# Half-sized weight buffers with a planned eviction, a gather ring of seven rows, and gate rows computed at each use

## The edit

The ring has seven places, counted on through all blocks. The two weight buffers of 2 MiB become eight of 1 MiB, each for half a chunk; a half that still lies in a buffer is not loaded again, and the plan evicts the one whose next use is farthest, out of those that the last half used is not among. Chunks read by columns are laid out in HBM so that a half is a half of the columns. The two held gate rows are gone: g1 is made inside each project stage, g2 once per block at the end of the side work, both into h_tile. One modulation side buffer moves into the last weight half. The scratch for descriptors of dynamic DMA is set to 4096.

```diff
-RING = 8
+RING = 7
...
-    BUFS = 2
+    HALVES = 8
...
+    def place_halves(self):
...
+        held, landed, n = [None] * self.HALVES, [0] * self.HALVES, 0
+        for r in readers:
...
+            there = [b for b in range(self.HALVES) if held[b] is not None and
+                     (weights[held[b]].source, weights[held[b]].h) == (r.source, r.h)]
+            if there:
+                r.buf = there[0]
+            else:
+                empty = [b for b in range(self.HALVES) if held[b] is None and (b < self.HALVES - 1 or n >= side_done)]
+                old = [b for b in range(self.HALVES) if held[b] is not None and held[b] <= n - 2]
+                r.buf = empty[0] if empty else max(old, key=lambda b: (again[held[b]], -held[b]))
+                r.before = None if empty else weights[held[r.buf]]
+                r.after_side = bool(empty) and r.buf == self.HALVES - 1
+                r.loads = True
+                landed[r.buf] += 16
+                self.loads.append(r)
+            r.landed = landed[r.buf]
+            held[r.buf] = n
+            n += 1
...
-        return alone(p.gate_row(0, G2)) + written(stages | {"s": select}, SELECT_WITH_EVEN, 0.7) + written(stages, EVEN_LEFT)
+        return written(stages | {"s": select}, SELECT_WITH_EVEN, 0.7) + written(stages, EVEN_LEFT)
...
+    p.beside(0, 0, [lambda: second(select), lambda: ffn_prep(0, 1), lambda: alone(p.gate_row(0))])
+    p.beside(0, 1, [lambda: even(2), lambda: ffn_prep(0, 2), lambda: alone(p.gate_row(0))])
...
+    p.beside(1, 3, [lambda: alone(p.gate_row(1))])
...
-        g1_row = sb("g1_row", [P, D])
-        g2_row = sb("g2_row", [P, D])
...
-        weights = sb("weights", [P, Plan.BUFS, KD, COLS])
+        weights = sb("weights", [P, Plan.HALVES, KD // 2 * COLS])
...
+                old = c.before
+                if c.after_side:
+
+                    sp.wait_ge(side_used, 8 * len(plan.units))
+                if old and old.tile:
+
+                    sp.wait_ge(full[old.tile.bank], old.tile.full_after[old.part])
+                elif old:
+
+                    sp.wait_ge(half_used, old.used)
+                sp.dma_start(weights[:, c.buf, :], A["chunks"][c.source, :, c.h * 2048:(c.h + 1) * 2048]).then_inc(landed[c.buf], 16)
...
-                    k = n % RING
+                    k = (base + n) % RING
...
             def project(s):
+                evacuate(h_tile, s.row, tile_ap(s.row, 1024), "row_ready")
...
-                step(dve.tensor_tensor(h_tile, tile_ap(t, 1024), g1_row[:], ALU.mult))
+                step(dve.tensor_tensor(h_tile, tile_ap(t, 1024), h_tile, ALU.mult))
...
             def project(s):
+                pe.wait_ge(S["mod_ready"], s.mods)
+                claim(s.row)
+                rows(tile_of(s.row), lambda k: mod[:, s.layer, G1, k:k + 1], True, True).then_inc(full[s.row.bank], 1)
...
-    nc = bacc.Bacc("TRN2", target_bir_lowering=False, num_devices=1)
+    nc = bacc.Bacc("TRN2", target_bir_lowering=False, num_devices=1, dynamic_dma_scratch_size=4096)
```

More of the change, by code:

```diff
@@ L76, in __init__ @@
         self.parts, self.bank = parts, None
[L79 to L84, removed]
+class Half:
+    def __init__(self, source, h):
+        self.source, self.h, self.buf, self.landed, self.loads, self.before = source, h, None, None, False, None
+        self.tile, self.part, self.used, self.after_side = None, None, None, False
+class Keys:
+    def __init__(self, cols, after, place):
+        self.cols, self.after, self.place, self.landed = cols, after, place, None
 class Unit:
@@ L106, in claim, with read @@
         self.claims.setdefault(phase, []).extend(tiles)
[L108 to L111, removed]
+    def read(self, held, first, last, tile=None, part=0):
+        self.needs.setdefault(first, []).append(held)
+        self.dones.setdefault(last, []).append(held)
+        held.tile, held.part = tile, part
 class Plan:
     DUOS = 3
-    BUFS = 2
+    HALVES = 8
     FIRST = 8
@@ L123, in __init__ @@
     def __init__(self):
-        self.chunks = []
+        self.loads = []
         self.units = []
@@ L134, in tile, with chunk @@
         return Tile(parts)
[L136 to L143, removed]
+    def chunk(self, source):
+        return [Half(source, 0), Half(source, 1)]
     def place(self):
@@ L155, in place @@
                 n += 1
[L156 to L170, removed]
+        self.place_halves()
@@ new lines, in place_halves @@
+    def place_halves(self):
+        readers, used = [], 0
+        for s, phase in self.order:
+            for held in s.needs.get(phase, ()):
+                readers.append(held)
+            if s.kind == "side":
+                side_done = sum(isinstance(r, Half) for r in readers)
+            for held in s.dones.get(phase, ()):
+                if isinstance(held, Half) and held.tile is None:
+                    used += 1
+                    held.used = used
+        weights = [r for r in readers if isinstance(r, Half)]
+        again, coming = [], {}
+        for n in range(len(weights) - 1, -1, -1):
+            what = (weights[n].source, weights[n].h)
+            again.append(coming.get(what, len(weights) + 1))
+            coming[what] = n
+        again.reverse()
+        held, landed, n = [None] * self.HALVES, [0] * self.HALVES, 0
+        for r in readers:
+            if isinstance(r, Keys):
+                self.keys_loaded[r.place] += 16
+                r.landed = self.keys_loaded[r.place]
+                self.loads.append(r)
+                continue
+            there = [b for b in range(self.HALVES) if held[b] is not None and
[10 more added lines that the diff above has]
+                landed[r.buf] += 16
+                self.loads.append(r)
+            r.landed = landed[r.buf]
+            held[r.buf] = n
+            n += 1
@@ L208, in side, with gate_row @@
         return sums, turned
-    def gate_row(self, layer, sec):
-        s = Stage("gate_row", layer=layer, which=sec, cost=(2,))
+    def gate_row(self, layer):
+        s = Stage("gate_row", layer=layer, cost=(2,))
         s.tile = self.tile()
         s.claim(0, s.tile)
-        s.mods = self.mod_counts[layer, sec]
-        self.take("row_ready")
+        s.mods = self.mod_counts[layer, G2]
+        s.ready = self.take("row_ready") + 1
+        self.gate2 = s
         return s
@@ L284, in gating @@
         s.claim(4, s.mt)
-        s.read(s.vg, 0, 1, s.vt, 0)
-        s.read(s.u, 2, 3, s.ut, 0)
+        s.read(s.vg[0], 0, 0)
+        s.read(s.vg[1], 1, 1, s.vt)
+        s.read(s.u[0], 2, 2)
+        s.read(s.u[1], 3, 3, s.ut)
         s.u_ready = self.take("u_ready")
@@ L319, in project @@
         s = Stage("project", b=b, which=which, cost=(1, 1.3, 1.3, 1.5, 1.3, 2.5) if which == "even" else (2.5, 1.3, 1.3, 2.5))
-        s.rows = self.so_far("row_ready")
-        s.tile = self.tile(2)
+        s.tile, s.row = self.tile(2), self.tile()
+        s.ready = self.take("row_ready") + 1
+        s.layer = 0 if which == "even" else 1
+        s.mods = self.mod_counts[s.layer, G1]
         s.chunks = [self.chunk((OUT_CH if which == "even" else PW2_CH) + j) for j in range(2)]
@@ L326, in project @@
             s.turn = [self.tile(), self.tile()]
-            s.claim(0, s.turn[1])
+            s.claim(0, s.row, s.turn[1])
             s.claim(1, s.tile)
@@ L330, in project @@
             for j in range(2):
-                s.read(s.chunks[j], 1 + j, 4 + j, s.tile, j)
+                s.read(s.chunks[j][1], 1 + j, 1 + j)
+                s.read(s.chunks[j][0], 4 + j, 4 + j, s.tile, j)
             s.left = self.take("left_ready", 2)
         else:
-            s.claim(0, s.tile)
+            s.claim(0, s.row, s.tile)
             for j in range(2):
-                s.read(s.chunks[j], 2 * j, 2 * j + 1, s.tile, j)
+                s.read(s.chunks[j][0], 2 * j, 2 * j)
+                s.read(s.chunks[j][1], 2 * j + 1, 2 * j + 1, s.tile, j)
         s.x = self.take("x_updated")
@@ L348, in conv_in @@
             s.claim(4 * j, s.out[j])
-            s.read(s.chunks[j], 4 * j, 4 * j + 3, s.out[j], 0)
+            s.read(s.chunks[j][0], 4 * j, 4 * j + 1)
+            s.read(s.chunks[j][1], 4 * j + 2, 4 * j + 3, s.out[j])
         s.sig = self.take("sig_ready", 2)
@@ L381, in select @@
             else:
-                new.append(self.key((layer * 2048 + half * 1024, layer * 2048 + (half + 1) * 1024),
+                new.append(Keys((layer * 2048 + half * 1024, layer * 2048 + (half + 1) * 1024),
                                     s.s[1] if half and not layer else ("ht_ready", s.ht), layer * half))
@@ L388, in select @@
         for phase, (what, q, part) in enumerate(s.work):
-            if what == "linear" and part == 0:
-                s.claim(phase, s.q[q])
-                s.read(s.chunks[q], phase, phase + 1, s.q[q], 0)
+            if what == "linear":
+                if part == 0:
+                    s.claim(phase, s.q[q])
```

(85 more changed lines are left out.)

47 lines of the change are left out of this document (24 added, 23 removed).

## The program it belongs to

```python
for l in range(DEPTH):                                   # DEPTH = 2
    sh1, sc1, g1, sh2, sc2, g2 = jnp.split(silu(c) @ ada_w[l] + ada_b[l], 6, axis=-1)
    h = modulate(x, sh1, sc1)                            # rms_norm(x) * (1 + sc1) + sh1
    if l % 2 == 0:
        y, _ = even_mixer(h, modulate(ctx, csh1, csc1), ...)   # ev_w_in: q, k, v, u, vg; ev_w_out
    else:
        y = conformer_conv(h, pw1_w, pw1_b, dw_w, dw_b, ln_g, ln_b, pw2_w, pw2_b)
    x = x + g1 * y
    x = x + g2 * peer_ffn(modulate(x, sh2, sc2), peer_wq[l], peer_keys[l], peer_down[l], peer_up[l])

def peer_ffn(h, wq, keys, w_down, w_up):                 # in blocks of 128 tokens
    q = (xb @ wq).reshape(n, 8, 2, 128)
    s = einsum('nhpd,hpkd->nhpk', q, keys)
    # top 16 of each half, top 16 of their 256 sums: idx (n, 8, 16), g = softmax(top_s)
    act = gelu(einsum('nhkd,nd->nhk', w_down[idx], xb))
    return einsum('nhk,nhkd->nd', g * act, w_up[idx])
```

## Baseline

| what | before |
|---|---|
| time, median of three | 3222.92 us |
| profiled execution: span | 3226.1 us |
| the timed runs beside it | 3222.25, 3222.92, 3227.22 us |
| busy share: PE, DVE, ACT, POOL | 73%, 69%, 40%, 37% |
| bytes moved, mean rate | 1286.05 MB, 399 GB/s |
| moved by the software queue (gathers and side loads) | 1124.14 MB |
| moved by the hardware queue (weight chunks and the rest) | 159.45 MB |
| chain of waits by engine | DMA 33%, PE 31%, DVE 20%, ACT 8%, issue 7% |

### Its profile

One profiled execution on the slowest core, in us unless ns is written; L12 is line 12 of the kernel. 1 busy time (PEld: TensorE's weight loads), 2 busy tenths in 40 slices (PEclk: granted clock), 3 DMA queues, 4 the chain that ended last, 5 costly groups with the idle time before them and its releaser, 6 DMA issues.

```text
span 3226.1 us, 38561 instructions
## 1 busy us (share of the span) xinstructions
PE 2352.4 (73%) x13032; PEld 919.0 (28%) x13032; DVE 2215.5 (69%) x5652; ACT 1284.6 (40%) x3707; POOL 1194.8 (37%) x1076
## 2 busy tenths in 40 slices
PE   6997778576775878876685796956686667867776
PEld 2335225122341235431151251511143112511110
DVE  2325875866568655869849968599948996795444
ACT  3223463345434553533434534333343433443333
POOL 1102343433334342335433434335433453344332
PEclk9998789688887888887797796967688667966666
DMA  8778999999999999999999999999999999999998
GB/s 333 260 300 344 415 375 423 410 398 406 410 422 414 418 401 421 391 422 410 419 404 416 401 418 420 392 404 397 421 399 421 405 421 391 421 399 422 421 421 357
DMA packets 169766, 1286.05 MB, mean 399 GB/s; under 512 B 19552, under 2 KB 20448, under 8 KB 23392
## 3 DMA queue, kind: packets, MB, share of 16 engines
q0 software_dynamic: 154368, 1124.14, 85.4%
q1 hardware_dynamic: 15200, 159.45, 11.9%
HBM read 1281.42 MB, written 2.10 MB: 398 GB/s over the span
## 4 chain that ended last, share of the span: by engine, by line
DMA 33%; PE 31%; DVE 20%; ACT 8%; issue 7%; POOL 1%; DVEq 0%; SPq 0%; ACTq 0%; POOLq 0%
DMA ring<-in_experts,expert 32%; PE psum L1798 11%; DVE ring L1500 8%; PE psum L1564 7%; PE psum L1578 4%; PE psum L1744 4%; DVE arena L1391 2%; PE psum L1536 1%; PE psum L1595 1%; ACT shares_of L1128 1%; ACT diag L1129 1%; DVE arena L1419 1%; PE psum L1550 1%; ACT acts L1127 1%; ACT L1127 1%
## 5 line engine op out<-in xcount | busy, mean ns | idle before, releaser
L1798 PE MATMUL psum<-ring,diag 64*64 64x512 f32 x8192 | 1430.3, 805 | 746.7 <-ACT diag L1129 739.8
L852 POOL DMA_INDIRECT ring<-in_experts,expert x1024 | 1169.0, 1142 | 1807.0 <-PE psum L1798 1666.0
L1500 DVE CUSTOM_DVE_ANT_0 ring<-ring,h 128x1024 f32<-128x1024 f32 x1024 | 1230.9, 1223 | 530.3 <-DMA ring<-in_experts,expert 499.9
L1127 ACT ACTIVATE acts<-dots 128x1 f32<-128x1 f32 x1024 | 206.7, 202 | 1475.0 <-DVE dots L1500 1431.4
L1798 PEld LDWEIGHTS psum<-ring,diag 64*64 64x64 f32 x8192 | 286.4, 162 | 1719.5 <-ACT diag L1129 1519.6
L1129 ACT ACTIVATE diag<-ident_half,shares_of 128x64 f32<-128x64 f32 x1024 | 356.4, 348 | 33.3
L1128 ACT ACTIVATE shares_of<-acts,gate 128x1 f32<-128x1 f32 x1024 | 302.0, 295 | 33.3
L1391 DVE SCALAR_TENSOR_TENSOR arena<-kept,taps,arena 128x128 f32<-128x128 f32 x960 | 262.6, 345 | 0.1
L1578 PEld LDWEIGHTS psum<-arena,weights 128*128 128x128 f32 x2048 | 234.2, 192 | 48.9 <-issue 47.0
L1578 PE MATMUL psum<-arena,weights 128*128 128x128 f32 x2048 | 245.7, 278 | 0.1
L878 ACT ACTIVATE arena<-psum 128x512 f32<-128x512 f32 (+1 forms) x105 | 65.5, 624 | 206.0 <-PE psum L1578 119.6
(11 more groups left out here) (166 smaller groups left out, 1519.3 us busy)
## 6 DMA issues: line engine op xcount, KB each, us to landing
weights<-in_chunks SPq DMA_DIRECT2D x70, 2048.0 KB
ring<-in_chunks POOLq DMA_DIRECT2D x46, 1024.0 KB, 7.2
ring<-in_experts,expert POOLq DMA_INDIRECT x1024
arena<-in_chunks SPq DMA_DIRECT2D x10, 512.0 KB
x<-in_x SPq DMA_DIRECT2D x1, 2048.0 KB, 19.8
kept<-in_chunks POOLq DMA_DIRECT2D x2, 1024.0 KB, 19.9
out_x<-x SPq DMA_DIRECT2D x4, 512.0 KB
ring<-in_ctx SPq DMA_DIRECT2D x1, 1024.0 KB, 9.6
```

The lines of the kernel that those rows point to most:

```text
L852: pool.indirect_dma_start(out=ring[:, k, :], out_offset=None, in_=table, in_offset=bass.IndirectOffsetOnAxis(ap=expert[:, s.b % 2, n:n + 1 ...
L1127: step(act.activation(acts[:, k:k + 1], dots[:, k:k + 1], ACT.Gelu))
L1500: dve.tensor_tensor_reduce(out=ring[:, k, 0:D], in0=ring[:, k, 0:D], in1=h2[:, s.b % 2, :], scale=1.0, scalar=0.0, op0=ALU.mult, op1=ALU.a ...
L1798: pe.matmul(ffn_out[rows_out, r * COLS:(r + 1) * COLS], diag[rows_in, k, :], ring[rows_in, k, D + n * COLS:D + (n + 1) * COLS], start=Fals ...
```

## Forecast, written ahead of the run

Transfers were taken to bound the kernel from about 340 us to the end. 3223 us, minus 100 for weight loads saved, plus 16 for the lost ring place, gave 3139 us, range 3105 to 3185.

## On the chip

New time over old: 1.0042, so close to no change.

The kernel after takes 3240.76 us, median of eight runs (3234.15 to 3244.41), against 3225.59 us for the kernel before (3221.59 to 3232.22) measured beside it. The ratio is 1.0042, 95% interval 1.0033 to 1.0052: 15 us slower, where 84 us faster was forecast.

What follows compares the result with a forecast made beforehand.

Steps and rivals of the forecast that it cites:

- One MiB less saves 2.56 us: From about 340 us on, each MiB not loaded saves 2.56 us at 410 GB/s; 39 halves found save 100 us.
- Seven places cost 16 us: In dense DVE stretches, seven ring places instead of eight sometimes leave DMA without a free place: 16 us added.
- Loads run one or two halves ahead, as before: Weight loads still start only one or two halves ahead, as in the kernel before; no time was added for this.
- The twelve more gate-row products: Eight small matmuls each, on a PE with 100 us free in 350; off the path, no time added.
- The last block: With hardly any work beside the gather, the rate there is still only 421 GB/s; transfers bound the kernel to the end.
- The rival that seven places are too few beside bursts: Beside DVE's bursts the mean rate from 340 us on falls 5%, adding 140 us: 3263 us; chance of slower 0.08.

## Afterwards

### Why the prediction was wrong

The change was forecast to save 84 us and loses 15, because two costs, a lost ring place and weight halves (1 MiB each) that land late, outweigh a gain from fewer bytes that was much smaller than the bytes' transfer time. With only the ring cut from eight places to seven, the kernel before took 3275.31 us against 3226.42: 49 us. With loads allowed to start four halves ahead instead of two, the kernel after took 3222.31 us, 19 us less than as it is, with 11 MiB more to load.

**"One MiB less saves 2.56 us": the term that failed most plainly, in price.** The forecast took the DMA engines' busy share of 0.99 to 1.00 beside the gather as proof that every byte costs its transfer time, and put 100 us on 39 MiB. The count was low (47 were saved) and the price too high. With all 136 MiB of reloads left out the kernel before took 3116.91 us against 3223.42: 107 us, or 0.78 us a MiB. The part that reuse saves was worth more than this mean: with eight places, reuse, and loads four halves ahead, so that hardly a half is late, 27 MiB saved brought 38 us, 1.4 each. In the selection's linear stage PE is busy for 30 of 30 us, GpSimd waits about 16 of them for PE to free a place, and the weights use the idle transfer time: the gather moved 8.41 MB in 30 us beside 4.21 MB of weights and 8.72 MB without any. Without reloads the engines' busy share there is 0.79 at 292 GB/s, so the 1.01 of before was in good part the weights' own. The DMA engines were full, but with two streams, and the one that sets the end, the gather, was there held up by PE. In the pointwise convolution behind it the gather gained somewhat more, 20.37 against 18.79 MB in 60 us.

In the 60 us from 1250 us on of the kernel without reloads the busy share is 0.93 while the rate is 341 GB/s, 81% of the 421 of the last block. The Trainium skill ("Perfetto Trace Analysis", Identifying the Most-Contended Engine) says to judge DMA by HBM utilization and not by occupancy, which misleads with 16 engines; these two numbers agree.

**"Seven places cost 16 us": mis-sized, 49 us measured.** The forecast took the mean share of DVE as the measure and set 16 us without a sum. With the place alone taken away, the rate fell most where PE was busiest, not DVE: around the pointwise convolution (PE busy 288 of 350 us, DVE 232) the rate fell from 409 to 396 GB/s with seven places and the same loads, and in a later stretch (PE 244, DVE 284) from 410 to 406 only. Counted between the same gathers the picture is flatter: the block of gathers that starts at 1046 us lost 11.7 us, the six others with side work 4 to 8 each, and the last block, without side work, 0.8. So the place is needed beside the side work and nowhere else; that PE more than DVE holds the places is suggested, not shown.

**"Loads run one or two halves ahead, as before": wrong, and put at nothing.** Before, a 2 MiB chunk was fetched during the two phases that read the other chunk, and hardly an instruction waited for weights (1.8 us). After, evicting the farthest next use mostly means evicting the half read two uses ago (57 of the 93 loads in the plan), so a load has one phase to land. A half took 9.2 us to land (median, beside up to seven queued gathers), while 1 MiB is 2.5 us of transfer at 421 GB/s; a phase of 32 matmuls with its gather slot took 4.8 us. PE's matmuls now stood 31.8 us and its weight load 48.1 us, for the same halves (the 79.9 us of the profile are their sum). In the trace the matmuls that free ring places stand behind such a wait in PE's order, so they are held back too. With loads four halves ahead both together waited 5.1 us.

The Trainium skill ("DMA: Bandwidth & Descriptors", Queues, rings and completion order) says that each DMA engine takes turns between the queue rows that have work. As an estimate, a half with every second turn would land after 5.0 us (1 MiB at half of 421 GB/s), and one that waits for all seven queued gathers after 20. The measured 9.2 us lie between, so a half does not stand behind the whole queue; no run here timed such a load without the gather in the mixed stretches.

**The sum as measured, an estimate.** At 1.4 us a MiB, 47 MiB take out 66 us. The lost place adds 49. Late halves add about 34: 19 us measured, and 11 MiB at 1.4 that hid a part of it. That gives +17, and +15 was measured. The 19 us are measured on the kernel itself, so the sum tests only the other prices: they give 1 us less than before for seven places with loads four halves ahead (36 MiB saved), and 4 less was measured. PE's own wait of 31.8 us is near the 34. Against the forecast the three errors are of like size: 34 us too much for the bytes, 33 too little for the place, 34 left out for lateness. The price of a MiB at seven places is the weak point of this sum. With seven places and loads four halves ahead (3222.31 us), 36 MiB are saved. Against the kernel after without any reuse (3303.12 us) that brought 81 us, 2.25 each; against the kernel before with seven places (3275.31 us) 53 us, 1.5 each. Those two, with the same bytes, lie 28 us apart mostly from the start of the gather: by 1000 us the one without reuse is nine gathers behind the other, and at 2000 us still nine. At that start it fetches halves early, beside the first gathers, which land after 22.0 us instead of 14.5; that this is the cause was not tested. So 1.5 is the better figure for the rest of the run.

**What was right.** The twelve more gate-row products lie off the path: added alone, they are 53 us of PE and the kernel took 3226.56 us against 3226.66. The smaller descriptor scratch, about which the forecast said nothing, alone gave 3225.67. The last block stayed bound by the transfers at 421 GB/s. The rival that seven places are too few beside bursts was named, and priced at 140 us; the lost place alone measured 49. That the time came out in the direction of this rival is partly luck: the late halves and the low price of the bytes, which it did not have, made up the rest.

### What to carry to other kernels

Where two streams keep the DMA engines full, ask for each stage which of them waits for compute: bytes of the other one, moved in that time, cost less than their transfer time (0.78 us a MiB on the mean here, not 2.56), and taking them away leaves idle transfer time. Do not size a ring by mean shares of busy time: here the cost of a place showed only with the place taken away alone. When an eviction rule keeps data for reuse, check how early the replaced loads may then start; here two more halves of lead were worth more than eleven halves found.

### What the runs showed of the hardware that was not expected

A busy share of 0.97 of the DMA engines went with 354 GB/s, where 1.01 goes with 421. The row is a window of the kernel without weight reloads: us, then busy time and count of PE, PE's weight loads, DVE, ACT and GpSimd, granted clock of PE, DMA share, GB/s.

```profile
1280.00:1310.00 30.00, 30.00 (x176) 18.81 (x169) 22.50 (x70) 10.38 (x33) 10.66 (x10) 1.00 0.97 354
```

The share is 4% lower and the rate 16%, so the share alone would have hidden most of the difference. And the descriptor scratch of 4096 made no difference with up to eight gathers queued: ratio 1.0000 (0.9990 to 1.0010).
